# Output and gate passes in groups of three, a new tile order, a later fetch of x, and two low halves on GpSimd in a two-layer decoder trunk

### Which function is being tuned?

```python
def _gated_deltanet(x, w_in, conv_w, a_log, dt_bias, norm_g, w_out):
    qkv, z, beta_logit, a_logit = jnp.split(x @ w_in, [...], axis=-1)
    q, k, v = split(silu(causal_conv(qkv, conv_w)))        # 8 heads of 128
    ...                                                    # chunks, triangular solve, scan over chunks
    o = _rmsnorm(_unchunk(o), norm_g).reshape(bsz, t_len, GDN_V)
    o = o * jax.nn.silu(z)
    return o @ w_out

for i in range(DEPTH):                                     # DEPTH = 2
    y = mixer_i(x)
    x = _layernorm(DEEPNORM_ALPHA * x + y, ln_g[i], ln_b[i])
```

### What does the change do?

1. `TILE_ORDER` is another order of the 24 tiles; k and v tiles come earlier, q tiles later.
2. The names of the queues stand in another order for PE, ACT and DVE. On PE the two scans come first, the output passes ahead of the filler alone; before, the output passes of t=1 came first.
3. Gate and output passes are planned and issued in groups of three (one half of 512 columns) instead of six.
4. The planner is told that slices 40 and 41 land late (12 us), that their highs come after the last square of the scan (slice 40) or after the last turn of the outputs (from 41 on), and the lows of 42 and 43 after the last low half of the outputs.
5. Slices 40 and 41 get their low halves from POOL instead of DVE.
6. SP waits until slice 39 has landed before it fetches the rows of x and what stands behind them.
7. The last projection takes both halves for slices 58 to 61, then the left half of 62 to 65, then the right half of 62 to 65.

The number of matmuls, copies and bytes is the same.

```diff
 TILE_ORDER = [(tile[0], int(tile[1])) for tile in (
-    "k0 k1 q0 v0 q1 k2 q2 v1 v2 q3 k3 v3 "
-    "k4 k5 k6 v4 q4 k7 v5 q5 v6 q6 v7 q7").split()]
+    "k0 k1 k2 v0 v1 k3 v2 q0 q1 v3 q2 k4 "
+    "v4 q3 k5 k6 q4 v5 k7 v6 q5 v7 q6 q7").split()]
...
 def low_on_pool(n):
-    return Q1_AT + 4 <= n < Q1_AT + 6 or Z1_AT <= n < OUT_AT[1] + 5
+    return Q1_AT <= n < Q1_AT + 2 or Q1_AT + 4 <= n < Q1_AT + 6 or Z1_AT <= n < OUT_AT[1] + 5
...
+LATE_LANDING = 12.0
...
-              (("pe", "out level scan0 turn scan1 prep query halo mm"), ("act", "prep tail end scan1 decays sq1 gate high sq0 tanh fetch values query scan0 level"),
-               ("dve", "tail scan1 scan0 prep low gate query turn piece level"), ("pool", "all"), ("sp", "out into"))
+              (("pe", "scan1 scan0 prep query level turn halo out mm"), ("act", "tanh values tail query end gate sq1 fetch prep high level scan0 decays scan1 sq0"),
+               ("dve", "tail prep turn scan1 scan0 piece gate low level query"), ("pool", "all"), ("sp", "out into"))
...
-        for i in range(8):
-            add("pe", "mm", ("Z", a, i), 1.58, ("dve", "low", Z_AT + 4 * a + i // 2, 1),
+        for i in range(16):
+            add("pe", "mm", ("Z", a, i), 0.77, ("dve", "low", Z_AT + 4 * a + i // 4, 1),
...
-            add("pe", ("halo", "out")[t], ("out", h, t), 1.53, ...
+            for half in range(2):
+                add("pe", ("halo", "out")[t], ("out", h, 2 * t + half), 0.76, ...
...
+                                                            n >= Q1_AT and (("act", "SO", GH - 1, NT - 1) if n == Q1_AT else ("act", "OT", len(TURNS) - 1, 0)),
+                                                            n >= LATE_FROM and ("dve", "low", n - LATE_RAW, 1)) if i == 0 else ()))
+        for i in range(0 if low_on_pool(n) else 2):
+            add("dve", "low", ("low", n, i), 0.66, ("act", "high", n, i), n >= Q1_AT and ("dve", "OG", len(TURNS) - 1, 1))
...
             wait_updated(sp, GH - 2)
+            last = OUT_AT[0] + NK - 1
+            sp.wait_ge(s_wraw[raw_slot(last)], 16 * (len(before_in_raw(last)) + 1))
             for t in range(WT):
                 sp.dma_start(x_tok[t], x_tok_in[t]).then_inc(S["s_x_tok"], 16)
...
-            def gate_project(a, j, t):
+            def gate_project(a, j, t, kk):
...
-            def out_head(h, t):
+            def out_head(h, t, half):
...
-            for k in range(NK):
+            for half, k in [(half, k) for k in range(NK // 2) for half in range(2)] + [(half, k) for half in range(2) for k in range(NK // 2, NK)]:
                 n = OUT_AT[1] + k
-                pe.wait_ge(S["a_oglo"], k // 4 + 1)
-                wait_low(pe, n)
-                for half in range(2):
-                    for i, (part, w) in enumerate(passes(n, slice(HALF * half, HALF * (half + 1)))):
...
+                if half == 0:
+                    pe.wait_ge(S["a_oglo"], k // 4 + 1)
+                    wait_low(pe, n)
+                for i, (part, w) in enumerate(passes(n, slice(HALF * half, HALF * (half + 1)))):
```

More of the change, by code:

```diff
@@ L161, in steps_of_first_layer @@
         for t in (1, 0):
-            add("pe", ("halo", "out")[t], ("out", h, t), 1.53, ("dve", "OG", TURN_OF[h], 1), ("dve", "low", OUT_AT[0] + h, 1),
-                ("dve", "zt", 1, 1), ("act", "V", GH - 1, 1), t == 0 and ("pe", "out", h, 1))
+            for half in range(2):
+                add("pe", ("halo", "out")[t], ("out", h, 2 * t + half), 0.76, ("dve", "OG", TURN_OF[h], 1), ("dve", "low", OUT_AT[0] + h, 1),
+                    ("dve", "zt", 1, 1), ("act", "V", GH - 1, 1), t == 0 and ("pe", "out", h, 3))
     for n in range(LATE_FROM + 2):
@@ L170, in steps_of_first_layer @@
         elif before < OUT_AT[0]:
-            free = ("pe", "Z", (before - Z_AT) // 4, 2 * ((before - Z_AT) % 4) + 1)
+            free = ("pe", "Z", (before - Z_AT) // 4, 4 * ((before - Z_AT) % 4) + 3)
         else:
-            free = ("pe", "out", before - OUT_AT[0], 0)
+            free = ("pe", "out", before - OUT_AT[0], 1)
         if 2 * RAW <= n < LATE_FROM:
@@ L252, in steps_of_first_layer @@
                 for t in range(WT):
-                    add("act", "gate", ("zt", a, t), 0.6, ("pe", "Z", a, 7), a and ("dve", "zt", 0, t) or
+                    add("act", "gate", ("zt", a, t), 0.6, ("pe", "Z", a, 15), a and ("dve", "zt", 0, t) or
                         ("dve", "piece", NG - 1, CONV_K - 1))
@@ L293, in plan @@
                 continue
-            ready = max([free.get(key[0], START[key[0]])] + [ends[d] + LATENCY[key[0] == "pe"] + (LANDING.get(d[1], 0) if d[0] != "dve" and (d[0], d[1][0]) not in (("act", "L"), ("act", "B")) else 0) for d in after])
+            ready = max([free.get(key[0], START[key[0]])] + [ends[d] + LATENCY[key[0] == "pe"] + ((LATE_LANDING if d[1] == "fetch" and d[2] >= Q1_AT else LANDING.get(d[1], 0)) if d[0] != "dve" and (d[0], d[1][0]) not in (("act", "L"), ("act", "B")) else 0) for d in after])
             if best is None or (round(ready, 3), rank) < best[0]:
@@ L828, in project @@
                     mm.then_inc(S["s_group"], 1)
[L830 to L832 removed]
+            def gate_project(a, j, t, kk):
+                if j == 0 and t == 0 and kk == 0:
                     pe.wait_ge(*((S["s_evac"], NG) if a == 0 else (S["s_zt"], 2)))
@@ L836, in gate_project @@
                 tokens = slice(HALF - WT * P + t * P, HALF - WT * P + (t + 1) * P)
-                for kk in range(2):
-                    k = 2 * j + kk
-                    for i, (part, w) in enumerate(passes(n, slice(HALF * kk, HALF * (kk + 1)))):
-                        mm = pe.matmul(ps[:, t, :], (act_hi, act_lo)[part][1][:, k, tokens], w,
-                                       start=(k == 0 and i == 0), stop=(k == NK - 1 and i == PASSES - 1))
-                if t:
+                k = 2 * j + kk
+                for i, (part, w) in enumerate(passes(n, slice(HALF * kk, HALF * (kk + 1)))):
+                    mm = pe.matmul(ps[:, t, :], (act_hi, act_lo)[part][1][:, k, tokens], w,
+                                   start=(k == 0 and i == 0), stop=(k == NK - 1 and i == PASSES - 1))
+                if t and kk:
                     mm.then_inc(S["s_wused"], 1)
```

33 lines of the change are left out of this document (15 added, 18 removed).

### Where does the old version spend its time?

One profiled execution on the slowest core, in us unless ns is written; L12 is line 12 of the kernel. 1 busy time (PEld: TensorE's weight loads), 2 busy tenths in 40 slices (PEclk: granted clock), 3 DMA queues, 4 the chain that ended last, 5 costly groups with the idle time before them and its releaser, 6 DMA issues.

```text
span 491.6 us, 11496 instructions; the slowest of 8 cores (483.9 to 491.6 us)
## 1 busy us (share of the span) xinstructions
PE 465.0 (95%) x4361; PEld 389.2 (79%) x4361; DVE 353.1 (72%) x757; ACT 274.4 (56%) x772; POOL 159.7 (32%) x321
## 2 busy tenths in 40 slices
PE   6999999899999999999999999999897899799993
PEld 6578888678888888888888888887775687698882
DVE  2677778578888777777877778787567469927774
ACT  3667657466464556755573666676342352657740
POOL 5002065460551431455513815300000011495710
PEclk9999999899999999999999999999895899999997
DMA  8725536226224223442424233335239538575411
GB/s 211 243 85 133 160 109 160 57 65 151 67 54 102 73 55 76 100 103 69 109 54 117 59 76 98 75 102 162 85 93 282 181 90 233 174 219 165 129 43 43
DMA packets 53158, 57.33 MB, mean 117 GB/s; under 512 B 37040, under 2 KB 39792, under 8 KB 53104
## 3 DMA queue, kind: packets, MB, share of 16 engines
q1 hardware_dynamic: 45024, 31.37, 25.4%
q10 hardware_dynamic: 8080, 25.23, 17.4%
HBM read 52.76 MB, written 2.79 MB: 113 GB/s over the span
## 4 chain that ended last, share of the span: by engine, by line
PE 75%; DMA 10%; DVE 8%; POOL 3%; issue 2%; ACT 1%; SPq 1%; ACTq 0%; POOLq 0%; DVEq 0%
PE ps L825 32%; PE ps L840 5%; PE ps L1032 4%; PE ps L994 3%; PE ps L980 3%; PE ps L1008 3%; PE ps L1085 2%; PE ps L893 2%; DMA w_raw<-in_a_w_out 2%; PE ps L1200 2%; DVE w_lo L566 2%; DMA blocks_in<-nT 2%; DMA decay<-gc_rows 1%; DMA state<-in_w_gates 1%; DMA blocks_out<-inverse 1%
## 5 line engine op out<-in xcount | busy, mean ns | idle before, releaser
L825 PE MATMUL ps<-act_hi,w_hi 128*128 128x512 f32 (+1 forms) x320 | 124.0, 388 | 2.3 <-DVE w_lo L566 2.0
L825 PE MATMUL ps<-act_hi,w_lo 128*128 128x512 f32 (+1 forms) x320 | 122.9, 384 | 0.0
L825 PE MATMUL ps<-act_lo,w_hi 128*128 128x512 f32 (+1 forms) x320 | 122.1, 382 | 0.0
L1474 DVE SCALAR_TENSOR_TENSOR conv<-xs,convw,conv 128x512 f32<-128x512 f32 (+1 forms) x120 | 85.6, 713 | 9.0 <-ACT xs L1252 7.6
L557 ACT ACTIVATE w_hi<-w_raw 128x512 fp32r<-128x512 f32 x132 | 75.8, 627 | 25.9 <-DMA w_raw<-in_a_w_out 7.2
L780 POOL TENSOR_TENSOR rank<-inverse,blocks 128x24 f32<-128x24 f32 (+10 forms) x120 | 43.8, 365 | 119.1 <-DMA blocks<-blocks_in 91.5
L566 DVE TENSOR_TENSOR w_lo<-w_raw,w_hi 128x512 fp32r<-128x512 f32 x102 | 66.4, 687 | 14.4 <-ACT w_hi L557 14.1
L825 PEld LDWEIGHTS ps<-act_hi,w_hi 128*128 128x128 f32 x320 | 60.5, 189 | 13.0 <-issue 5.2
L825 PEld LDWEIGHTS ps<-act_hi,w_lo 128*128 128x128 f32 x320 | 60.4, 189 | 7.8
L825 PEld LDWEIGHTS ps<-act_lo,w_hi 128*128 128x128 f32 x320 | 60.5, 189 | 7.4
L566 POOL TENSOR_TENSOR w_lo<-w_raw,w_hi 128x512 fp32r<-128x512 f32 x30 | 38.6, 1318 | 32.5 <-ACT w_hi L557 32.5
(11 more groups left out here) (247 smaller groups left out, 947.3 us busy)
## 6 DMA issues: line engine op xcount, KB each, us to landing
w_raw<-in_w_tiles ACTq DMA_DIRECT2D x23, 512.0 KB, 4.7
w_raw<-in_wb SPq DMA_DIRECT2D x16, 512.0 KB, 5.0
blocks<-blocks_in SPq DMA_DIRECT2D x32, 128.0 KB, 3.2
w_raw<-in_wa ACTq DMA_DIRECT2D x8, 512.0 KB, 4.1
w_raw<-in_a_w_out ACTq DMA_DIRECT2D x8, 512.0 KB, 4.0
w_raw<-in_b_w_out SPq DMA_DIRECT2D x8, 512.0 KB, 3.6
decay<-gc_rows ACTq DMA_DIRECT2D x7, 512.0 KB, 4.4
k_dec<-in_xt SPq DMA_DIRECT2D x4, 512.0 KB, 10.3
```

The lines of the kernel that those rows point to most:

```text
L825: mm = pe.matmul(ps[:, g % 2, 0:WIDTH[g]], lhs[:, k * P:(k + 1) * P], rhs[:, k, cols], start=(i == 0), stop=(i == GROUP - 1))
L1474: ins = dve.scalar_tensor_tensor(conv[b][:, :], xs[b][:, first:first + wide], convw[:, k, tile:tile + 1], conv[b][:, :], ALU.mult, ALU.add)
```

### How fast was the old version?

| | |
|---|---|
| time, median of 3 runs | 494.2 us (493.26 to 494.58) |
| profiled execution | 494.31 us, span of its slowest core (core 7) 491.6 us |
| spans of the eight cores | 483.9 to 491.6 us |
| PE busy | 465.0 us (95%) |
| DVE, ACT, POOL busy | 353.1, 274.4, 159.7 us |
| HBM read | 52.76 MB, 113 GB/s over the span |

### Faster or slower?

Change in run time: -0.75%.

The median of the kernel after is 490.9 us (14 runs, 489.16 to 511.39) against 494.4 us of the kernel before on the same chip (14 runs); the ratio is 0.9925, 95% interval 0.9898 to 0.9952: 3.7 us faster. On a second chip the same two gave 490.1 and 493.9 us, ratio 0.9928 [0.9900, 0.9957]. On the second chip the mean span is 488.5 us before and 485.9 after.

What follows compares the result with a forecast made beforehand. PE was taken as full from 50 to 345 us, then held by a late output-projection slice behind the fetch of x. Terms 3.5 + 0 + 1.0 - 0.5 + 0.7 = 4.7 us gave 489.6 from 494.3 us; range 483.5 to 495.0.

Steps and rivals of the forecast that it cites:

- The late fetch of x: Output passes: slices 38 and 39 land in about 4.0 us, the stall and half-clock passes go; 3.5 us won.
- Groups of three and the queue order: Gate passes to outputs on PE: bounds 3.5 us lost to some 2.5 us won; taken as 0.
- The first half: Gate passes on PE: groups of three with two scan steps take 1.13 us; gate passes end up to 3.5 us later.
- The second half: Output passes: scan steps moved ahead of the hole are gained behind it, last head's turn comes early; balances the loss to 0.
- the hole: PE between last gate pass and first output pass: behind the gate passes a serial chain of 8.8 us, little shortened by order.
- The tile order: First layer's projection tiles on PE: the 1.90 us stall may go or turn up elsewhere; 1.0 us won, bounds 1.9 either way.
- Lows on POOL: Low halves of slices 40 and 41: relieving DVE gains nothing, meeting POOL slows DVE; 0.5 us lost, bounds nothing to 3.2.
- the slower rival: ACT between last turn and first sum: late highs hold the layer norm; 494.9 to 498.7 us, put at 496.5; chance 0.09.
- Left half first: End of kernel: left half's 1.38 us of sum and statistics lie under the right half's passes; 0.7 us won.
- the early landing of slices 38 and 39: Sign for the late fetch: slices land at about 4 us, with no stall of PE among the output passes.
- the first sum 22 to 25 us after the first output pass: Confirming sign at the layer norm: first sum 22 to 25 us after the first output pass, 27.8 us before the change.
- a first sum that waits for a low of 42 or 43: Sign of a wrong prediction at the layer norm: the first sum waits for one of these low halves.

Runs made afterwards that it cites:

- experiment nine: Kernel after with low halves of slices 40 and 41 back on DVE and DVE's low of slice 43 behind the first layer norm; ratio 0.9916, mean span 484.6 us.

### Why was the prediction right in its total and wrong in its terms?

490.9 us against 489.6 forecast: the sum of 4.7 us came out as 3.7. Its terms did not, and they missed in both directions, so the near hit of the sum is luck.

- **The late fetch of x, 3.5 us.** The mechanism held: slices 38 and 39 land early, no PE stall is left among the output passes, the DMA share between 370 and 380 us is 0.39. The size failed. 3.5 us was the distance from core 7, one of the three cores with the longest stalls (2.0 us), to core 2, which had none; on the mean core the stretch was 26.3 us, so bringing every core to the 24.3 of core 2 would win 2.0 us. The wait alone won 1.2, as slice 41 then landed late, and the half-clock passes that the forecast counted with the stall stayed. Nor were slices on time on core 2 (38 and 39 took 8.4 and 7.4 us), as its own stage in the kernel before shows (columns as in the earlier trace rows):

```profile
370.00:380.00 10.00, 8.33 (x25) 6.48 (x26) 7.37 (x20) 3.11 (x7) 0.00 (x0) 0.50 0.99 338
```

The DMA engines were as full there, and the clock as low, without a stall among its output passes. What the wait is worth is no constant: about 1 us in the old order, 4.7 us in the new one.

- **Groups of three and the queue order, 0 us.** The first half was right: the last gate pass comes 3.9 us later with groups of three than with six, 3.5 forecast, and two scan steps come every 1.14 us (361.47 to 362.61; 1.13 forecast). The second half was mis-sized: the forecast balanced it with 3.5 us behind the hole, and the output passes take 11.3 us less than with six, 6.2 us of it idle time. That holds for the queue names of the kernel after; with those of the kernel before, groups of six had only two scan steps left at the first output pass. DVE's stretch from gate factor to first low of the outputs went from 8.8 to 7.2 us (366.74 to 373.94). The experiments with the new order of queues, with either tile order and either size of group, all have a hole of 7.8 to 8.0 us, the three with the old one 10.5 to 15.2. So that gain goes with the queue order or with what the planner was told (parts 2 and 4), which stand in all of the former and in none of the latter; neither was tried alone.

- **The tile order, 1.0 us (bounds 1.9 either way).** In the new order 9.2 us on the profiled mean core are lost without it; in the old order 13.4 by the mean span are lost with it. The bounds came from the one stall that the trace showed; a stall that an order would make is in no row. It is the term that failed most. In the kernel after the stall of 1.90 us is gone, and one of 1.72 us stands at another step (L939 at 232.73 us, in the timeline above).

- **Lows on POOL, -0.5 us.** Mis-sized: about -2.1 us by the mean spans (485.9 to 483.8), 3.6 at the first projection. What was called the slower rival happens here in part: POOL's low of 41 meets DVE's lows of 42 and 43, and the sum is 1.6 us behind the passes. It is DVE that holds the sum, not ACT, whose last high ends at 400.45 us. That did not decide the sign, as 4.5 us had been won ahead of it. The Trainium skill, page "SBUF — State Buffer", section "Who interferes with whom", says that whichever of the two issues first holds the shared port for its whole instruction, and that a DVE instruction with at most one SBUF input, outside DVE's two-port modes, is not touched. The gated outputs (2.60 us beside a low of 2.59) and the sums (0.69 us) agree. The two streams of lows agree less: alone, DVE's follow 0.61 us apart (eight in 4.89) and POOL's 1.27 (two in 2.54), so four of each would take 7.5 us if no two ever overlapped, and both were done in 6.9 (396.89 to 403.81). The rule was a better guide to the size than the 0.5 us of the forecast: the gated outputs lost 2.0 us and DVE's four lows 3.2.

- **Left half first, 0.7 us.** As forecast: the time from the last pass to the end went from 7.9 to 7.3 us in every kernel that has it. In the last rows of the timeline above the left sum starts 2.8 us ahead of the last pass's end (480.81 to 483.57), and the aggregate comes 1.5 us behind it, 1.4 forecast; the earlier trace rows had the sum 0.7 us ahead.

Of what the prediction said would show it, the early landing of slices 38 and 39 came (3.3 to 4.6 us); the first sum 22 to 25 us after the first output pass did not (30), and a sign that it named for being wrong, a first sum that waits for a low of 42 or 43, did.

The step that failed is the sum itself: it added parts as if each had one price. Take one part out of the kernel after and it loses 5 to 9 us (wait, groups, tiles) or wins 2 (lows); put one into the kernel before and it gives about 1 (wait) or loses 13 (tiles). Why the new tiles fit the new queue order and not the old one is shown only as far as the stalls above and the scan steps left at the first output pass; which queue's place does it stays open.

### What carries over to other kernels?

Where a search has fixed the order of every engine, as here, do not count on parts having prices of their own: forecast the whole with a wide range, and take out one part at a time from the new kernel and put it alone into the old one before believing any of them. Before work is moved to an idle engine, look which instructions of the busy one it will run beside; here it was cheaper to do eight low halves on one engine than to share them. And keep one account of work, idle time and clock by stage: it shows at once that a gain was real, and where it was given back.

### What did the runs show that I had not expected?

Idle time of PE is often paid twice. In the kernel after PE stands 3.74 us ahead of 408.55 us, and the four transposes behind it take 1.09 us at a granted clock of 0.50. In experiment nine (its last two rows above) they took 0.63 us at 1.00 behind an idle time of 2.31 us, and the next four, behind 0.73 us more, took 1.12 at 0.50. Over an execution the clock costs 5 to 9 us in the kernels of this study (cores at a mean of 0.965 or more). Between 372 and 424 us it is lost ahead of 400 us in the kernel before, and for the greater part behind it in the kernel after.

The meeting of POOL and DVE was in the kernel before, too: the second layer norm's scaling takes 1.785 us beside a low of POOL, and the last two steps of that norm took 1.6 to 1.8 us in every kernel of this study.
